# Scan: gate, squares and norm of y made chunk by chunk inside the scan's loop

## The edit

Each chunk of 128 tokens is gated, squared and added over its four blocks within the loop, two or three iterations behind its y: GpSimd gates chunks 0 to 4 and adds the squares of chunks 0 to 3, VectorE does the rest, ScalarE squares. TensorE sums the first group's squares during the second group's states; the first group's scaling, high and low parts are spread over the second group's iterations. The projection's first two output blocks are interleaved so that the first group's four k blocks come before the second's. The high part takes the place of z, the low part that of xs.

```diff
             hi, lo = (hid_hi, hid_lo) if ff else src
-            for d in range(DB):
+            if r == R_SSD:
+                pe_out_ssd(pe)
+            for d in range(2 if r == R_SSD else 0, DB):
                 if RES[r] + d > 1:
                     pe.wait_ge(o_res, RES[r] + d - 1)
                 n = BASE["out", r] + d
@@ -898,8 +903,6 @@
                 for k in range(nk):
                     if ff and d == 0 and k == nk - 1:
                         pe.wait_ge(f_lo, FH[src] + nk)
-                    if r == R_SSD and d == 0:
-                        pe.wait_ge(y_low, k + 1)
                     mm = three_products(pe, d % 2, n, k, hi[:, k], lo[:, k], t, k == 0, k == nk - 1)
                 mm.then_inc(w_used, 1)
                 if d < len(mods):
@@ -1606,6 +1609,8 @@
                     pe.wait_ge(tk_bc, 3)
                 if q == 10:
                     pe.wait_ge(y_out, 12)
+                if q == 14:
+                    pe_gate(pe, 0)
                 if q >= 2:
                     pe.wait_ge(s_st, q - 1)
                 pe.matmul(bank(6 + q % 2), btok[:, c, P * g:P * g + P], xw[:, q % 2, :],
@@ -1653,6 +1658,72 @@
 
 
         YU = [(g, c, hf) for g in range(2) for c in range(NT) for hf in range(2)]
+
+        def gated(g, q):
+            return xs[:, 4 * g:4 * g + 4, P * q:P * q + P], z[:, 4 * g:4 * g + 4, P * q:P * q + P]
+
+        def add_squares(eng, g, q, half, acc_, n):
+            sq = sqy[:, q % 2]
+            eng.wait_ge(m_sq, 6 * g + q + 1)
+            eng.tensor_tensor(sq[:, 0:2], sq[:, 0:2], sq[:, 2:4], ALU.add).then_inc(half, 1)
+            eng.wait_ge(half, n)
+            eng.tensor_tensor(bc[:, g, P * q:P * q + P], sq[:, 0], sq[:, 1], ALU.add).then_inc(acc_, 1)
+
+        def pool_gate(pool, g, u):
+            if u % 2 and u >= 3:
+                q = (u - 3) // 2
+                y, zz = gated(g, q)
+                pool.wait_ge(y_out, 12 * g + 2 * q + 2)
+                pool.tensor_tensor(y, y, zz, ALU.mult).then_inc(m_z, 1)
+            if u % 2 == 0 and u >= 4:
+                q = (u - 4) // 2
+                add_squares(pool, g, q, m_half, m_acc, 4 * g + q + 1)
+
+        def dve_gate(dve, g):
+            y, zz = gated(g, 5)
+            dve.wait_ge(y_out, 12 * g + 12)
+            dve.tensor_tensor(y, y, zz, ALU.mult).then_inc(m_zd, 1)
+            add_squares(dve, g, 4, m_halfd, m_accd, 2 * g + 1)
+
+        def dve_gate_last(dve, g):
+            add_squares(dve, g, 5, m_halfd, m_accd, 2 * g + 2)
+
+        def act_gate(act, g, q):
+            if q < 5:
+                act.wait_ge(m_z, 5 * g + q + 1)
+            else:
+                act.wait_ge(m_zd, g + 1)
+            if q >= 2:
+                act.wait_ge(m_acc, 4 * g + q - 1)
+            elif g:
+                act.wait_ge(m_accd, 2 * g)
+            act.activation(sqy[:, q % 2], gated(g, q)[0], ACT.Square).then_inc(m_sq, 1)
+
+        def pe_gate(pe, g):
+            pe.wait_ge(m_acc, 4 * g + 4)
+            pe.wait_ge(m_accd, 2 * g + 2)
+            for c0, c1 in ((0, 512), (512, T)):
+                mm = pe.matmul(pair(2)[:, c0:c1], ones, bc[:, g, c0:c1], start=True, stop=True)
+            mm.then_inc(m_ss, 1)
+
+        def act_gate_norm(act, g):
+            act.wait_ge(m_ss, g + 1)
+            act.activation(bc[:, g, :], pair(2), ACT.Ln, bias=eps, scale=1.0 / 512).then_inc(m_ln, 1)
+            act.wait_ge(m_ln, g + 1)
+            act.activation(bc[:, g, :], bc[:, g, :], ACT.Exp, scale=-0.5).then_inc(m_rs, 1)
+
+        def dve_normed(dve, b):
+            dve.wait_ge(m_rs, b // 4 + 1)
+            dve.scalar_tensor_tensor(out=xs[:, b, :], in0=xs[:, b, :], scalar=vb[:, VB_SSD + b:VB_SSD + b + 1],
+                                     in1=bc[:, b // 4, :], op0=ALU.mult, op1=ALU.mult).then_inc(m_y, 1)
+
+        def act_high(act, b):
+            act.wait_ge(m_y, b + 1)
+            act.copy(y_hi[:, b, :], xs[:, b, :]).then_inc(y_rnd, 1)
+
+        def dve_low_part(dve, b):
+            dve.wait_ge(y_rnd, b + 1)
+            dve.tensor_tensor(y_lo[:, b, :], xs[:, b, :], y_hi[:, b, :], ALU.subtract).then_inc(y_low, 1)
 
         def pool_y(pool, g):
             for v in range(12 * g, 12 * g + 12):
@@ -1675,6 +1746,7 @@
                     pool.tensor_tensor(rr[:, v % 2, dr_, :].rearrange("p (h n) -> p h n", n=P),
                                        c_(tri).rearrange("p (o n) -> p o n", o=1).broadcast_to([P, 4, P]),
                                        head_bc(dtk[:, 1, c, h0:h0 + 4], P), ALU.mult).then_inc(y_r, 1)
+                pool_gate(pool, g, v % 12)
 
         def directions(c):
 
@@ -1704,6 +1776,8 @@
                         pe.wait_ge(g_done, 12 * g + 12)
                     if v >= 2:
                         pe.wait_ge(y_m, 2 * (v - 1))
+                    if v == 13:
+                        pe.wait_ge(m_ln, 1)
                     pe.matmul(y_bank(v, 0), c_(C_UF), rr[:, v % 2, 0, :], start=True, stop=False)
                     pe.matmul(y_bank(v, 0), c_(C_UB), rr[:, v % 2, 1, :], start=False, stop=True).then_inc(y_seg, 1)
                     if v >= 2:
@@ -1753,6 +1827,15 @@
                     act.wait_ge(y_t, v - 1)
                 c0, c1 = 256 * directions(c)[0], 256 * directions(c)[-1] + 256
                 act.activation(ee[:, v % 2, 512 + c0:512 + c1], y_bank(v, 1, c0, c1), ACT.Exp).then_inc(y_e, 1)
+                u = v % 12
+                if u % 2 == 0 and u >= 4:
+                    act_gate(act, g, (u - 4) // 2)
+                if g == 1 and u in (2, 4, 6, 8):
+                    act_high(act, u // 2 - 1)
+            act_gate(act, g, 4)
+            if g == 0:
+                act_gate(act, g, 5)
+                act_gate_norm(act, g)
 
         def dve_y(dve, g):
             for v in range(12 * g, 12 * g + 13):
@@ -1796,54 +1879,48 @@
                                                      scalar=dskip[:, b:b + 1], in1=y_bank(v, 2, c0 + P * pp, c0 + P * pp + P),
                                                      op0=ALU.mult, op1=ALU.add)
                     x.then_inc(y_s, 1)
-
-
-        def pool_merge(pool):
-            pool.wait_ge(y_out, 24)
-            for b in range(8):
-                pool.tensor_tensor(xs[:, b, :], xs[:, b, :], z[:, b, :], ALU.mult).then_inc(m_z, 1)
+                    u = v % 12
+                    if g == 1 and u in (1, 3, 5, 7):
+                        dve_normed(dve, u // 2)
+                    if g == 1 and u in (4, 6, 8, 10):
+                        dve_low_part(dve, u // 2 - 2)
+            dve_gate(dve, g)
+            if g == 0:
+                dve_gate_last(dve, g)
+
 
         def act_merge(act):
             act.wait_ge(y_out, 24)
-            for c in range(2):
-                act_split(act, BASE["out", R_SSD] + c)
-            for b in range(8):
-                act.wait_ge(m_z, b + 1)
-                if b >= 2:
-                    act.wait_ge(m_ss, b - 1)
-                act.activation(sqn[:, b % 2, :], xs[:, b, :], ACT.Square).then_inc(m_sq, 1)
-            for g in range(2):
-                act.wait_ge(m_ss, 4 * g + 4)
-                if g == 1:
-                    act.wait_ge(m_y, 4)
-                act.activation(rsn, pair(2 + g), ACT.Ln, bias=eps, scale=1.0 / 512).then_inc(m_ln, 1)
-                act.wait_ge(m_ln, g + 1)
-                act.activation(rsn, rsn, ACT.Exp, scale=-0.5).then_inc(m_rs, 1)
-                for b in range(4 * g, 4 * g + 4):
-                    act.wait_ge(m_y, b + 1)
-                    act.copy(y_hi[:, b, :], xs[:, b, :]).then_inc(y_rnd, 1)
-
-        def pe_merge(pe):
+            act_split(act, BASE["out", R_SSD])
+            act_gate(act, 1, 5)
+            act_split(act, BASE["out", R_SSD] + 1)
+            act_gate_norm(act, 1)
+            for b in range(4, 8):
+                act_high(act, b)
+
+        def dve_merge(dve):
+            dve_split(dve, BASE["out", R_SSD])
+            dve_gate_last(dve, 1)
+            dve_split(dve, BASE["out", R_SSD] + 1)
+            dve_normed(dve, 4)
+            for b in range(5, 9):
+                if b < 8:
+                    dve_normed(dve, b)
+                dve_low_part(dve, b - 1)
+
+        def pe_out_ssd(pe):
+            b, r = BASE["out", R_SSD], RES[R_SSD]
             pe.wait_ge(y_out, 24)
-            for b in range(8):
-                pe.wait_ge(m_sq, b + 1)
-                for c0, c1 in ((0, 512), (512, T)):
-                    mm = pe.matmul(pair(2 + b // 4)[:, c0:c1], ones, sqn[:, b % 2, c0:c1], start=b % 4 == 0, stop=b % 4 == 3)
-                mm.then_inc(m_ss, 1)
-
-        def dve_merge(dve):
-            for c in range(2):
-                dve_split(dve, BASE["out", R_SSD] + c)
-            for b in range(9):
-                if b < 8:
-                    dve.wait_ge(m_rs, b // 4 + 1)
-                    dve.wait_ge(m_sq, b + 1)
-                    dve.scalar_tensor_tensor(out=xs[:, b, :], in0=xs[:, b, :], scalar=vb[:, VB_SSD + b:VB_SSD + b + 1],
```

(22 more changed lines are left out.)

## The program it belongs to

```python
def ssd_merge(y_f, y_b_rev, xs, z):
    m = xs.shape[1]
    y = (y_f + jnp.flip(y_b_rev, 1) + d_skip[:, None] * xs).reshape(bsz, m, SSD_DI)
    y = rms_norm((y * jax.nn.silu(z)).reshape(bsz, m, SSD_G, SSD_DI // SSD_G))
    return y.reshape(bsz, m, SSD_DI) * ssd_norm
...
y = jnp.concatenate([ssd_merge(yf, yb, xs, z), o.reshape(bsz, -1, MLA_HEADS * MLA_DV)], axis=-1) @ w_out
```

## The kernel as it stood

| | |
|---|---|
| measured, median of 3 | 3370.18 us (3364.86 to 3372.57) |
| the profiled execution: its own time, its span | 3373.55 us, 3371.8 us |
| busy in the span | PE 96%, PEld 87%, DVE 47%, ACT 29%, POOL 8% |
| busy 1390 to 1410 us, inside the second group's loop | PE 20.00, DVE 12.49, ACT 4.72, POOL 11.90 us |
| busy 1430 to 1452 us, behind the loop | PE 14.08, DVE 7.71, ACT 11.62, POOL 16.12 us |
| granted clock in these two stretches | 1.00, 0.92 |

### One profiled run, no edit

The page is one execution under the profiler, slowest core; times in us unless marked ns, Lnnn a source line. Parts: engine busy times, 40 slices in busy tenths (PEclk is TensorE's granted clock), DMA queues, the critical chain, the costliest instruction groups (busy, mean ns, idle before and its releaser), DMA issues.

```text
span 3371.8 us, 44352 instructions
## 1 busy us (share of the span) xinstructions
PE 3236.4 (96%) x18259; PEld 2927.0 (87%) x18259; DVE 1583.1 (47%) x2328; ACT 964.5 (29%) x1453; POOL 266.5 (8%) x316
## 2 busy tenths in 40 slices
PE   5999999999999999899999999999999998999999
PEld 4999999987669894478999999999999976678887
DVE  6744536424552636636624354442225457743333
ACT  3211212346441321133212112321212345732222
POOL 1100000200001005620000001000000100000000
PEclk8999999999999999999999999999999999999999
DMA  5533424311004220014513242232224220023332
GB/s 185 174 100 100 125 65 139 117 44 52 7 1 126 63 65 4 1 38 121 160 57 94 75 125 88 82 94 60 65 63 142 65 63 14 2 81 94 100 94 94
DMA packets 381726, 272.91 MB, mean 81 GB/s; under 512 B 17410, under 2 KB 357625, under 8 KB 381433
## 3 DMA queue, kind: packets, MB, share of 16 engines
q1 hardware_dynamic: 356217, 182.50, 18.6%
q0 software_dynamic: 25344, 88.09, 8.4%
HBM read 262.16 MB, written 8.39 MB: 80 GB/s over the span
## 4 chain that ended last, share of the span: by engine, by line
PE 90%; ACT 4%; DVE 2%; issue 2%; POOL 1%; DMA 1%; SPq 0%; ACTq 0%; DVEq 0%
PE ps L458 75%; PE ps L671 2%; PE ps L1216 1%; PE ps L1111 1%; PE ps L1337 1%; PE ps L1191 1%; PE ps L1197 1%; PE ps L1207 1%; PE ps L1707 1%; ACT gpt L1369 1%; PE ps L1741 1%; PE ps L1014 1%; PE ps L1724 1%; PE ps L1708 1%; DMA u_sb<-in_ctx 1%
## 5 line engine op out<-in xcount | busy, mean ns | idle before, releaser
L458 PE MATMUL ps<-u_hi,w_hi 128*128 128x384 f32 (+2 forms) x2992 | 827.8, 346 | 18.6 <-DVE u_lo L599 13.6
L448 DVE TENSOR_TENSOR w_lo<-ring,w_hi 128x1024 fp32r<-128x1024 f32 (+3 forms) x357 | 415.6, 1165 | 870.0 <-ACT w_hi L433 676.0
L458 PE MATMUL ps<-u_hi,w_lo 128*128 128x384 f32 (+2 forms) x2992 | 821.7, 344 | 0.0
L458 PE MATMUL ps<-u_lo,w_hi 128*128 128x384 f32 (+2 forms) x2992 | 820.9, 344 | 0.0
L458 PEld LDWEIGHTS ps<-u_hi,w_hi 128*128 128x128 f32 x2992 | 541.4, 189 | 46.3 <-issue 22.4
L458 PEld LDWEIGHTS ps<-u_lo,w_hi 128*128 128x128 f32 x2992 | 542.0, 189 | 22.5 <-issue 1.7
L458 PEld LDWEIGHTS ps<-u_hi,w_lo 128*128 128x128 f32 x2992 | 541.3, 189 | 21.0
L433 ACT CAST w_hi<-ring 128x1024 fp32r<-128x1024 f32 (+3 forms) x229 | 221.6, 969 | 1039.0 <-PE ps L458 992.9
L458 PE MATMUL ps<-hid_hi,w_hi 128*128 128x384 f32 (+1 forms) x1232 | 344.6, 349 | 0.0
L458 PE MATMUL ps<-hid_lo,w_hi 128*128 128x384 f32 (+1 forms) x1232 | 343.3, 348 | 0.0
L458 PE MATMUL ps<-hid_hi,w_lo 128*128 128x384 f32 (+1 forms) x1232 | 342.0, 347 | 0.0
(11 more groups left out here) (261 smaller groups left out, 3298.1 us busy)
## 6 DMA issues: line engine op xcount, KB each, us to landing
ring<-in_w_ff_in SPq DMA_DIRECT2D x176, 512.0 KB, 3.8
m_in<-in_w_mod POOLq DMA_DIRECT2D x128, 512.0 KB, 4.0
ring<-in_w_ff_out SPq DMA_DIRECT2D x64, 512.0 KB, 3.6
ring<-in_w_in_e SPq DMA_DIRECT2D x26, 512.0 KB, 3.8
ring<-in_w_ff_out SPq DMA_DIRECT2D x32, 384.0 KB, 3.1
m_first<-in_w_mod POOLq DMA_DIRECT2D x16, 512.0 KB, 13.3
ring<-in_w_out_e SPq DMA_DIRECT2D x16, 512.0 KB, 3.7
ring<-in_w_in_o SPq DMA_DIRECT2D x12, 512.0 KB, 3.7
```

The lines of the kernel that those rows point to most:

```text
L448: dve.tensor_tensor(w_lo[:, b:b + WIDE[n]], ring[:, s:s + WIDE[n]], w_hi[:, b:b + WIDE[n]], ALU.subtract).then_inc(w_split_lo, 1)
L458: mm = pe.matmul(ps_at(p, c0, c1) if halved else pair(p)[:, c0:c1], w, x[:, c0:c1], start=start and i == 0, stop=stop and i == 2)
```

## Forecast, written ahead of the run

TensorE was taken to bound the scan, running without a gap, and to wait behind it for GpSimd's gates, norm, rounding and low parts. Forecast: 3370 - 21 gain + 31 loss = 3380 us, range 3362 to 3396.

## Measured

The edit cost 0.54% of the run time.

The changed kernel takes 3390.46 us (median of 5 runs, 3388.67 to 3391.59) against 3370.18 us of the kernel before on the same chip (3364.86 to 3374.73): ratio 1.0054, 95% interval 1.0041 to 1.0067, slower by 20.3 us.

A forecast was written before the change was run, and what follows sets the result against it.

The forecast's parts named there:

- The gain behind the loops, 21 us: Between the last y and the projection's fifth k block: of 29.8 us, all but 4.6 of projection work and 4 exposed goes.
- What stays exposed there: Behind the last y: the last gate, the first weight split and the norm's matmul, estimated at 4 us.
- Even iterations, where the rr stands behind the adds of the squares, late by 2.3 us: In the scan: GpSimd waits for ScalarE's square, then adds and rr make 7.3 us against an iteration of 5.04.
- The shorter context iterations: In the scan: they hide less of GpSimd's added work, about 3 us more loss.
- Odd iterations, where the rr stands behind the gate, late by 0.9 us: In the scan: the gate starts once y is added, so the next rr is ready at 1413.3 instead of before 1412.40.
- The loss is the lateness of rr, at an unchanged rate of TensorE: In the scan: late rr costs 3.2 us in each of eight chunks, 26 us, plus about 3 in context iterations.
- The change of groups, 2 us: Between the two groups: DVE's tail adds about 2 us of loss.
- The new work of VectorE and ScalarE fits their idle time: The additions to Vector and ScalarE fit their idle time; no loss was put on them.
- the case in which the waits cost nothing: Strongest opposing case: GpSimd has the next rr ready in spite of its waits, only the group change costs, 3351 us.

## Looking back

### Why the direction was right and the loss was mis-sized

The main cause of the slowdown: GpSimd works its queue in order, and the change put into that queue, between the products called rr that TensorE needs at the start of each iteration, a gate that waits for y and adds that wait for ScalarE's squares. rr comes late and TensorE waits 24.9 us for it over the two loops (0.8 before). With the same gates, squares and adds issued one or two iterations later, where nearly nothing has to be waited for, that wait is 1.6 us, the loops take 60.6 and 61.5 us instead of 76.4 and 81.4, and the kernel takes 3358.37 us, 13.2 faster than the kernel before on its chip instead of 20.3 slower. The Trainium skill says in "PSUM — Partial Sum Buffer", Engine vs sequencer instructions, that the queues of ScalarE, VectorE and GpSimd are strictly first in, first out; the trace agrees: the rr at 1314.61, whose inputs were there, started only after the wait of 4.29 us for the square.

Point by point:

- *The gain behind the loops, 21 us.* Right: the stage from the last y to the end of the projection went from 96.44 to 74.12 us, 22.3 less. What stays exposed there, put at 4 us without a row for it, is 2.8 us up to the first product and 1.3 for the norm's.
- *Even iterations, where the rr stands behind the adds of the squares, late by 2.3 us.* Right in mechanism and nearly in size for the first group, 2.44 us; in the second group up to 3.4 us, since there VectorE's low parts slow the rr by 0.7 us (below). The shorter context iterations, put at about 3 us more, add 0.23 us to each of four waits, 0.9 us.
- *Odd iterations, where the rr stands behind the gate, late by 0.9 us.* Wrong as a sum: the two delays were added in each of eight chunks, but the delay of the adds hides that of the next gate. While TensorE idles for the late rr, y is added, so the gate starts at once, and the next rr is about in time. Only behind the first gate of each group, with no adds ahead of it, did the delay appear, 0.82 us. Where the adds alone were moved one iteration later, eight such waits did appear, 10.9 us together, and the kernel took 3367.32 us; the squares and y came within 0.2 us of each other there, so that run does not part the two.
- *The loss is the lateness of rr, at an unchanged rate of TensorE.* This is the step that failed. The loops lost 40.7 us where 29 were forecast. Waiting makes up 24.1 of it (24.9 - 0.8); 15.7 are the same 400 instructions per loop running longer (64.61 and 66.90 us busy against 56.74 and 59.06), at a granted clock of 0.90 and 0.86 against 1.00 and 0.96. Of these 15.7 us 2.9 lie in the first iteration of the two loops, ahead of all gates, where the kernel before was fast in one loop (3.90 us) and slow in the other (6.21) and the changed one slow in both (6.44 and 6.63), so they are not the waits' doing. The other 12.8 stand behind the waits: a pair of rr products took 1.99 us instead of 1.13 behind such a one. With TensorE kept busy by products of no use while rr was just as late, the clock stayed at 1.00 and the kernel took 3382.89 us, 8.1 above the kernel before on that chip; that is about 9 us less than the changed kernel, 1 to 17 by the ends of the intervals, and 9.5 us in the traces without the loops' first iterations. So the clock is a part of its own of the loss, of some 9 us by these runs.
- *The change of groups, 2 us.* Measured 2.8 (19.28 to 22.11); a wait of TensorE for VectorE's states, 2.3 us, is new there.
- *The new work of VectorE and ScalarE fits their idle time.* So it does where no wait stands in GpSimd's queue: with the gates, squares and adds later both did all of it in 3358.37 us. But VectorE's low parts slow GpSimd (below).

Forecast +10 us, measured +20.3. That the two are no further apart is in part luck: the waits were put at 29 us and came to 24.1, which offsets a part of the slow products, put at nothing. For the case in which the waits cost nothing the prediction named 3351 us; with the waits moved away the kernel takes 3358.37, and its loops still take 3.2 and 1.8 us more than before: 2.9 of the 3.2 in the first iteration, at a granted clock of 0.56, and 1.4 of the 1.8 in waits for rr.

### What to carry to other kernels

Work that is moved into the idle time of an in-order engine must have its inputs ready when its turn comes; otherwise the engine's idle time is not spent but handed on to whoever needs its next product. Move it an iteration or two later rather than to the first place where its inputs may exist: here that was the whole difference between 20.3 us slower and 13.2 us faster. When several waits of one iteration are added up, ask which of them hides the other, and price each wait of TensorE with the slow products that can stand behind it.

### What the runs showed of the hardware

*A wait can cost TensorE more than the wait.* The granted clock has two levels, 1.2 and 2.4 GHz. Behind the first wait of 2.44 us in the first loop it stayed at the upper one (1.13 us for two products), behind the next of the same length it fell (1.99). So it did behind six of the changed kernel's eight waits of 2.4 to 3.4 us; behind the last, of 3.38 us, it stayed up (1.12). With the adds alone moved later it fell behind one wait of 2.63 us (2.07) and behind none of the seven shorter ones, of 0.82 to 1.91 us. What sets the one against the other these runs do not show. The Trainium skill, "TensorE: Matmul & The Clock Gate", Part 1, names these two levels as the idle and the busy state of the engine; the trace agrees, as the first pair of products of an iteration took 1.0 to 1.1 or 2.0 to 2.1 us.

*VectorE slows GpSimd.* Timeline of the changed kernel, second group:

```profile
1413.31 2.75 POOL L1746 TENSOR_TENSOR rr<-cst,dtk 128x512 f32<-128x512 f32 x2
...
1413.86 1.30 DVE L1726 TENSOR_TENSOR y_lo<-xs,y_hi 128x768 fp32r<-128x768 f32 x1
...
1416.12 2.08 PE L1781 MATMUL ps<-rr,cst 128*128 128x512 f32 x2 [3.16 <-POOL rr L1746]
```

Beside VectorE's low part the pair of rr took 2.75 us instead of 2.04, and the low part 1.30 instead of 0.95; the difference is in TensorE's wait, 3.16 against 2.44 us in the first group, which has no low parts. So it is in all four such waits of the second group. The Trainium skill, "SBUF — State Buffer", Who interferes with whom, says that a VectorE instruction with two inputs in SBUF contends with a GpSimd instruction that reads SBUF; the low part is one (y and its high part), and the trace agrees.

*The products that kept TensorE busy, of f32 operands, stand in the trace as two matmul instructions each.* 11 of them, of 256 columns, are 22 instructions, and one takes 0.43 us: 14 took 6.31 us, 11 took 5.02.
